# Five more own-token tiles in split halves: both C tiles, the first and last q tile, the first z tile

## The chip, the cores and the metric

The kernel runs on the eight cores of one Trainium2 chip, as one program per core with no exchange between cores. The metric is the device time of the slowest core in microseconds; lower is better.

## The reference, cut to what matters

One encoder layer is applied with the same weights to a batch of 256 tokens and one of 1024 tokens, D_MODEL = 1024. One projection of the normalised input feeds three branches and their gates:

```python
xn = rms_norm(x, p['norm_mix_g'])
proj = xn @ p['w_in']
q, k, v, gu, gv, z, xbc, dt_raw, gates = jnp.split(proj, ...)
y_a = window_attention(q, k, v, ...)      # 8 heads of 64, window 128
y_b = spatial_gating(gu, gv, ...)         # LN over gelu(gv), mixed over chunks of 128 tokens, times gelu(gu)
y_c = ssd_branch(z, xbc, dt_raw, ...)     # conv of 3 taps, silu, scans both ways, times silu(z)
gt = sigmoid(gates)
h = x + (gt[0]*(y_a @ w_up_attn) + gt[1]*(y_b @ w_up_gmlp) + gt[2]*(y_c @ w_up_ssd)) @ w_out
out = h + square(relu(rms_norm(h) @ w_ff1)) @ w_ff2
```

All of it is in float32. The last 256 columns of xbc are C, the matrix with which the scan's state is read out; the convolution over tokens needs one token more on either side of a core's own.

## The kernel before

Each core computes 172 tokens of its own (OWN) with a halo of 128 on either side (HALO = 428) and 600 further tokens of its sequence for the scan. Everything lies with features on partitions and tokens along the columns, so a product is a chain of eight steps (KD = 8) of a 128x128 weight tile against the columns of the tokens. The weights come in 146 tiles (TILES) in a fixed order, which is the program order on TensorE:

- 0 and 1 B, 2 to 9 x, 10 to 13 gv, 14 to 17 u, 18 and 19 C, 20 k, 21 v, 22 to 25 q, 26 to 33 z, 34 to 57 gates, then the late tiles (ab, c, out, ff1, ff2).

A tile is multiplied in one of three ways. `whole` (L415) is a float32 matmul of the raw tile, which runs as two instructions per step, each with its weight load. `products` (L419 to L421) splits weights and operand each into a high half in fp32r and the remainder, and runs three fp32r matmuls. `crossed` (L426, L428) does the same with two: the high weights against both halves of the operand side by side, and the low weights against the high half. It leaves two sums in the bank, columns 0 to 171 and 172 to 343, which must be added on the way out. Tiles in SPLIT have their weights split, tiles in PAIRED are own-token tiles that use `crossed`; before, these are u (14 to 17) and gate tiles 42 to 44 and 49 to 57. C, q, z and the other gate tiles are `whole`. The operand pair for `crossed` is xo_pair, made once from xo (172 tokens and a border column on either side) by L990 on ScalarE and L1384 on VectorE.

Splitting a tile's weights is the work of two other engines: `high_half` (L854) on ScalarE writes w_hi, `low_half` (L1181) on VectorE writes w_lo from w_raw and w_hi. Both have three slots (NPART = 3), so the high half of a split tile waits until the split tile three before it is done on TensorE. For `crossed` tiles ScalarE also copies the second sum out of the bank (`copy_cross`, L862, into `cross`), and VectorE adds it to the first (`add_cross`, L1418). For `whole` tiles VectorE only copies (L1427, or L1433 for C).

ScalarE and VectorE run one loop each over n. In step n they first take out tile n - 1 (`copy_cross` on ScalarE; the add or copy on VectorE), then make the halves of tile n + 2, and then do what is written for that n. The order of that is fixed by hand, and each engine works strictly through it. Near the change it is:

- n = 16: ScalarE copies the turned gv tokens into vt; n = 17: VectorE takes their mean into g_stat (g_mean, L1493), and ScalarE squares them (L1050, into `waste`); n = 18: the inverse root.
- n = 19 and 20: ScalarE does the middle tap of C's convolution (L1064), VectorE the two others (L1497, L1499) and the normalisation of vt. n = 21: silu of C (L1069).
- n = 22: VectorE's bounded decay sums (L1554); n = 23: ScalarE's sixteen exponentials of them (L1122), VectorE's four cb products (L1513); n = 23 and 24: yab, the mixed gv times u (L1519); n = 25: three long products (L1562, L1566).
- n = 26: ScalarE squares k and q (L1076, L1078) for the norms, after the last q tile (25) has been taken out.

TensorE (the loop that begins with `for n in range(NALL, FIRST["ab"])`) waits before a tile for its weights (`weights_ready`: the low half, or the load of a whole tile), and for its bank (`bank_free`). Tiles 10 to 17 alternate between two banks, the later ones rotate over three. The wait is on the count of tiles taken out (unit_read), which runs in tile order:

```python
def bank_free(pe, v):        # v = n - 10 for these tiles, THREE = 8
    ...
    elif v == THREE + 2:
        pe.wait_ge(state_read, KD // 2)
    else:
        pe.wait_ge(unit_read, v - (1 if v < THREE + 2 else 2))
```

Between the tiles TensorE does small work for the branches: `turn_gates` after 15, `c_times_b` (L554) and `mix(0)` (L544) after 22, `mix(1)` after 23, which waits for the first yab, `turn_values` after 24, `square_sums` (L570, L573) after 26, which waits for the squares of k and q, and from tile 28 on the scores.

SyncE loads the weight tiles in order into six slots of w_raw (NRAW = 6): the load of tile n waits until tile n - 6 is done with the slot, which for a split tile is its low half and for a whole tile the matmuls. Ahead of tile 26 it waits for tile 21 on TensorE and loads the bias rows and the edge mask of the attention (L388, L389).

Of the kernel before, what the change touches and what calls it, by code (L numbers as in the profile page):

```python
# [19 lines left out]
ALU = mybir.AluOpType  # L20
# [50 lines left out]
PAIRED = [*range(14, 18), *range(42, 45), *range(49, 58)]  # L71
# [7 lines left out]
def build_program():  # L79
# [12 lines left out]
    with ExitStack() as ctx:  # L92
# [25 lines left out]
        with ExitStack() as s0:  # L118
            cross, ff_t = sb("cross", [P, 2, OWN], F32, s0), sb("ff_t", [P, 2, OWN], F32, s0)
            sq_ring, sq_total, root2 = (sb("sq_ring", [P, 2, OWN], F32, s0), sb("sq_total", [P, OWN], F32, s0),  # L120
                                        sb("root2", [P, OWN], F32, s0))
            wdt, wdt_s = sb("wdt", [P, KD, 32], F32, s0), sb("wdt_s", [P, KD, 2, 32], F32R, s0)
        with ExitStack() as s0:
            b_hi1 = sb("b_hi1", [P, 2, NCTX, P], F32R, s0)
        pad_7 = sb("pad_7", [P, 2152])
# [29 lines left out]
        with ExitStack() as s2:  # L155
            kT, vT = sb("kT", [P, HALO], F32, s2), sb("vT", [P, HALO], F32, s2)
            gv, q = sb("gv", [P, G, GVW], F32, s2), sb("q", [P, G, OWN], F32, s2)
            with ExitStack() as s3:
# [13 lines left out]
                with ExitStack() as s4:  # L172
                    bias = sb("bias", [P, HEADS, 344], F32, s4)
                    S = sb("scores", [P, HEADS, KEYS], F32, s4)
                    edge_rows, probs_T = sb("edge_sb", [HPAD, 2, KEYS], F32, s4), sb("probs_T", [KB, 2, 3 * HALF], F32, s4)
                    v_tok, stat = sb("v_tok", [KB, 2, 3, P], F32, s4), sb("stat", [HALF, 2, 5, HEADS], F32, s4)
                    other = sb("other", [HALF, 8, HALF], F32, s4)
                    xo_pair = sb("xo_pair", [P, 2, KD, OWN], F32R, s4)
# [83 lines left out]
        def bank_of(n):  # L262
            return bank_at(place(n))
# [12 lines left out]
        def read_out(engine, n):  # L276

            engine.wait_ge(unit_read, place(n) + 1)

# [52 lines left out]
        with nc.Block() as block:  # L332
# [80 lines left out]
            def _(pe):  # L413
# [9 lines left out]
                def crossed(bank, n, k, x_both, first, last):  # L423

                    s = SPLIT[n] % NPART
                    pe.matmul(bank[:, 0:2 * OWN].rearrange("p (i t) -> p i t", i=2), w_hi[:, s, k], x_both, start=first, stop=False,  # L426
                              skip_group_check=True)
                    return pe.matmul(bank[:, 0:OWN], w_lo[:, s, k], x_both[:, 0], start=False, stop=last, skip_group_check=True)  # L428
# [298 lines left out]
                for n in range(NALL, FIRST["ab"]):  # L727
# [8 lines left out]
                    for k in range(KD):  # L736
# [6 lines left out]
                        elif n in PAIRED:  # L743
                            mm = crossed(bank, n, k, xo_pair[:, :, k], first, last)
                        elif kind == "C":
                            mm = whole(bank[:, 0:OWN + 2], n, k, xo[:, k], first, last)
                        else:
                            mm = whole(bank[:, 0:OWN], n, k, xo[:, k, 1:OWN + 1], first, last)
# [97 lines left out]
            def _(act):  # L846
# [9 lines left out]
                def copy_cross(n):  # L856
# [5 lines left out]
                    act.activation(cross[:, m % 2], bank_of(n)[:, OWN:2 * OWN], ACT.Identity).then_inc(b_copied, 1)  # L862
# [103 lines left out]
                for n in range(3, NALL + 5):  # L966
# [20 lines left out]
                    if n == 13:  # L987
                        act.wait_ge(rows_out, 48)
                        act.wait_ge(xo_ready, 4)
                        act.activation(xo_pair[:, 0], xo[:, :, 1:OWN + 1], ACT.Identity).then_inc(operand_high, 1)  # L990
# [176 lines left out]
            def _(dve):  # L1167
# [157 lines left out]
                for n in range(3, NALL + 5):  # L1325
# [56 lines left out]
                    if n == 13:  # L1382
                        dve.wait_ge(operand_high, len(OPERANDS) + 1)
                        dve.tensor_tensor(xo_pair[:, 1], xo[:, :, 1:OWN + 1], xo_pair[:, 0].bitcast(F32), ALU.subtract).then_inc(operand_low, 1)  # L1384
# [31 lines left out]
                def add_cross(n, to, counted):  # L1416
                    dve.wait_ge(b_copied, CROSSED.index(n) + 1)
                    dve.tensor_tensor(to, bank_of(n)[:, 0:OWN], cross[:, CROSSED.index(n) % 2], ALU.add).then_inc(counted, 1)  # L1418


                for n in range(NALL + 5, NTILES + 1):
                    kind, i = TILES[n - 1]
                    if n - 1 in PAIRED:
                        add_cross(n - 1, {"u": u, "gate": gates}[kind][:, i], unit_read)
# [6 lines left out]
                    elif kind == "C":  # L1431
                        tile_done(dve, n - 1)
                        dve.tensor_copy(c_raw[:, i], bank_of(n - 1)[:, 0:OWN + 2]).then_inc(unit_read, 1)  # L1433
# [319 lines left out]
```

## Time and profile before

| what | value |
|---|---|
| median of 3 runs (lowest, highest) | 530.2 us (529.84, 530.76) |
| time of the profiled execution | 529.8 us |
| its span on the slowest core (core 7) | 528.2 us |
| spans of the eight cores | 526.6 to 528.2 us |
| busy: PE, PEld, DVE, ACT, POOL | 517.6, 493.9, 357.8, 290.8, 74.9 us |
| moved by DMA | 92.33 MB, mean 175 GB/s |

PE is TensorE's matmuls and PEld its weight loads, DVE is VectorE, ACT is ScalarE, POOL is GpSimd, SP is SyncE; "SPq" is a DMA issue on SyncE's queue. Times of day are microseconds from the start of the span. A row of the timeline merges like instructions that follow each other and gives start, length, instruction, tile written and read, count, and, in brackets, the idle time before it with what ended it. A busy PE means that matmuls are in the pipe, which overlap; distances between starts say what a tile costs.

### The profile page before, as it was taken

Reading aid. Unit: us, or ns where it says so; the run is one execution under the profiler, and the core shown is the slowest. Engines: PE = TensorE matmul, PEld = TensorE weight load, DVE = VectorE, ACT = ScalarE, POOL = GpSimd, SP = SyncE. Lnnn points to the kernel's source line nnn. Section 1 sums busy time; section 2 is a strip of 40 time slices with the busy share of each in tenths; the row PEclk is TensorE's granted clock in tenths of the full one; section 3 lists DMA queues with packets and bytes.
Section 4 is the critical chain, followed back from the end, with each engine's and each line's share of the span. In section 5 each row is a group of like instructions: output and inputs, shape, how many; then the busy total and the mean of one; then the engine's idle time right before and its main releaser. Section 6 shows DMA issues by size and latency. Waiting matters only on the chain.

```text
span 528.2 us, 10871 instructions; the slowest of 8 cores (526.6 to 528.2 us)
## 1 busy us (share of the span) xinstructions
PE 517.6 (98%) x3622; PEld 493.9 (94%) x3622; DVE 357.8 (68%) x601; ACT 290.8 (55%) x505; POOL 74.9 (14%) x86
## 2 busy tenths in 40 slices
PE   6999999999999999999999999999999999999996
PEld 4979999999999999988989888999999999999996
DVE  3867697658556637668775556785479888776763
ACT  4956435443234484653839884452467777654542
POOL 0001000001000000000000023353244555300000
PEclk9999999999999999999999999999999999999998
DMA  7970113108007625965676731766688777776770
GB/s 187 302 256 2 41 45 119 42 1 161 1 1 215 224 68 153 287 232 205 211 192 234 258 129 51 234 209 241 230 273 261 239 240 246 259 244 234 248 204 15
DMA packets 29091, 92.33 MB, mean 175 GB/s; under 512 B 4291, under 2 KB 7939, under 8 KB 28652
## 3 DMA queue, kind: packets, MB, share of 16 engines
q1 hardware_dynamic: 28140, 87.26, 52.3%
q10 hardware_dynamic: 896, 4.37, 3.5%
q8 instruction: 30, 0.49, 0.5%
q14 instruction: 25, 0.20, 0.1%
HBM read 90.85 MB, written 2.86 MB: 177 GB/s over the span
## 4 chain that ended last, share of the span: by engine, by line
PE 93%; DMA 2%; ACT 2%; DVE 1%; SPq 1%; issue 1%; DVEq 0%; ACTq 0%
PE ps L426 25%; PE ps L415 19%; PE ps L428 10%; PE ps L419 8%; PE ps L420 8%; PE ps L421 8%; DMA w_raw<-in_w_tiles 2%; PE ps L466 1%; PE ps L611 1%; PE ps L585 1%; PE ps L483 1%; PE ps L631 1%; PE ps L484 1%; PE ps L485 1%; PE ps L626 1%; PE ps L597 1%
## 5 line engine op out<-in xcount | busy, mean ns | idle before, releaser
L1181 DVE TENSOR_TENSOR w_lo<-w_raw,w_hi 128x1024 fp32r<-128x1024 f32 x102 | 125.4, 1230 | 34.5 <-ACT w_hi L854 34.3
L854 ACT ACTIVATE w_hi<-w_raw 128x1024 fp32r<-128x1024 f32 x102 | 107.2, 1053 | 50.9 <-PE ps L421 26.6
L426 PE MATMUL ps<-hg,w_hi 128*128 128x344 f32 x256 | 69.7, 355 | 0.2 <-DVE ff_t L1418 0.2
L426 PE MATMUL ps<-hidden,w_hi 128*128 128x344 f32 x256 | 69.2, 353 | 0.0
L415 PEld LDWEIGHTS ps<-xo,w_raw 128*128 128x128 f32 x416 | 61.3, 189 | 3.4 <-issue 3.2
L415 PE MATMUL ps<-xo,w_raw 128*128 128x172 f32 (+1 forms) x416 | 64.1, 311 | 0.0
L428 PE MATMUL ps<-hg,w_lo 128*128 128x172 f32 x256 | 61.9, 242 | 0.0
L428 PE MATMUL ps<-hidden,w_lo 128*128 128x172 f32 x256 | 61.9, 242 | 0.0
L419 PE MATMUL ps<-xr,w_hi 128*128 128x300 f32 x160 | 48.6, 304 | 2.5 <-DVE xr L1252 2.5
L428 PEld LDWEIGHTS ps<-hg,w_lo 128*128 128x128 f32 x256 | 49.0, 191 | 0.0
L428 PEld LDWEIGHTS ps<-hidden,w_lo 128*128 128x128 f32 x256 | 48.9, 191 | 0.0
L426 PEld LDWEIGHTS ps<-hg,w_hi 128*128 128x128 f32 x256 | 48.1, 188 | 0.6 <-issue 0.5
L420 PE MATMUL ps<-xr,w_lo 128*128 128x300 f32 x160 | 48.2, 301 | 0.0
L421 PE MATMUL ps<-xr,w_hi 128*128 128x300 f32 x160 | 48.2, 301 | 0.0
L426 PEld LDWEIGHTS ps<-hidden,w_hi 128*128 128x128 f32 x256 | 48.1, 188 | 0.0
L419 PE MATMUL ps<-xh,w_hi 128*128 128x428 f32 (+1 forms) x128 | 45.7, 357 | 0.6 <-DVE xr L1252 0.3
L862 ACT ACTIVATE cross<-ps 128x172 f32<-128x172 f32 x64 | 19.8, 310 | 47.7 <-PE ps L428 47.7
L421 PE MATMUL ps<-xh,w_hi 128*128 128x428 f32 (+1 forms) x128 | 44.5, 348 | 0.0
L420 PE MATMUL ps<-xh,w_lo 128*128 128x428 f32 (+1 forms) x128 | 44.5, 347 | 0.0
L1638 POOL TENSOR_TENSOR hidden<-ff_t,hidden 128x172 fp32r<-128x172 f32 x32 | 35.0, 1093 | 35.2 <-ACT hidden L1164 35.2
L426 PE MATMUL ps<-xo_pair,w_hi 128*128 128x344 f32 x128 | 36.3, 358 | 0.5 <-DVE gates L1427 0.5
L419 PEld LDWEIGHTS ps<-xr,w_hi 128*128 128x128 f32 x160 | 30.2, 189 | 3.0 <-issue 2.8
(274 smaller groups left out, 1024.6 us busy)
## 6 DMA issues: line engine op xcount, KB each, us to landing
w_raw<-in_w_tiles SPq DMA_DIRECT2D x144, 512.0 KB, 4.8
decay<-s_ac_rows ACTq DMA_DIRECT2D x4, 516.0 KB, 6.9
s_bias_rows<-s_bias_row ACTq DMA_DIRECT2D x1, 2048.0 KB
stage<-in_x_T SPq DMA_DIRECT2D x3, 514.0 KB, 9.3
xin_more<-in_x_T SPq DMA_DIRECT2D x3, 514.0 KB, 10.4
grown<-s_ac_pairs SPq DMA_DIRECT2D x2, 688.0 KB, 9.5
w_mix_sb<-in_w_mix SPq DMA_DIRECT2D x1, 1032.0 KB, 11.0
bias<-s_bias_rows SPq DMA_DIRECT2D x1, 1026.0 KB, 8.3
```

Of the source, the lines that this page charges most:

```text
L415: return pe.matmul(out, w_raw[:, n % NRAW, k], x, start=first, stop=last)
L419: pe.matmul(out, w_hi[:, s, k], x_hi, start=first, stop=False)
L420: pe.matmul(out, w_lo[:, s, k], x_hi, start=False, stop=False)
L421: return pe.matmul(out, w_hi[:, s, k], x_lo, start=False, stop=last)
L426: pe.matmul(bank[:, 0:2 * OWN].rearrange("p (i t) -> p i t", i=2), w_hi[:, s, k], x_both, start=first, stop=False, skip_group_check=True)
L428: return pe.matmul(bank[:, 0:OWN], w_lo[:, s, k], x_both[:, 0], start=False, stop=last, skip_group_check=True)
L466: mm = pe.transpose(ps[:, M[t // 4], P * (t % 4):P * (t % 4 + 1)], src[:, start:start + P], IDENT)
L483: pe.matmul(out, b_hi[b][:, d, t], xw_hi[:, :, t], start=t == tiles[0], stop=False)
L854: act.activation(w_hi[:, m % NPART], w_raw[:, n % NRAW], ACT.Identity).then_inc(w_high, 1)
L862: act.activation(cross[:, m % 2], bank_of(n)[:, OWN:2 * OWN], ACT.Identity).then_inc(b_copied, 1)
L1181: dve.tensor_tensor(w_lo[:, s], w_raw[:, n % NRAW], w_hi[:, s].bitcast(F32), ALU.subtract).then_inc(w_low, 1)
L1638: pool.tensor_tensor(hidden[:, 1, i], ff_t[:, i % 2], hidden[:, 0, i].bitcast(F32), ALU.subtract).then_inc(hid_low, 1)
```

## The change

Tiles 18 and 19 (C), 22 and 25 (the first and last q tile) and 26 (the first z tile) join PAIRED and with it SPLIT. Their weights are now split by ScalarE and VectorE, they are multiplied by `crossed` in place of `whole`, and their two sums are added on the way out. For C the operand has its two border columns, so xo_pair, `cross` and the C tiles' two sums are 174 columns wide; the other tiles read columns 1 to 172 of the pair. A pad grows with `cross`.

```diff
-PAIRED = [*range(14, 18), *range(42, 45), *range(49, 58)]
+PAIRED = [*range(14, 20), 22, 25, 26, *range(42, 45), *range(49, 58)]
...
-            cross, ff_t = sb("cross", [P, 2, OWN], F32, s0), sb("ff_t", [P, 2, OWN], F32, s0)
+            cross, ff_t = sb("cross", [P, 2, OWN + 2], F32, s0), sb("ff_t", [P, 2, OWN], F32, s0)
...
-        pad_7 = sb("pad_7", [P, 2152])
+        pad_7 = sb("pad_7", [P, 2160])
...
-                    xo_pair = sb("xo_pair", [P, 2, KD, OWN], F32R, s4)
+                    xo_pair = sb("xo_pair", [P, 2, KD, OWN + 2], F32R, s4)
...
+        def width(n):
+            return OWN + 2 if TILES[n][0] == "C" else OWN
...
-                    s = SPLIT[n] % NPART
-                    pe.matmul(bank[:, 0:2 * OWN].rearrange("p (i t) -> p i t", i=2), w_hi[:, s, k], x_both, start=first, stop=False,
+                    s, w = SPLIT[n] % NPART, width(n)
+                    pe.matmul(bank[:, 0:2 * w].rearrange("p (i t) -> p i t", i=2), w_hi[:, s, k], x_both, start=first, stop=False,
                               skip_group_check=True)
-                    return pe.matmul(bank[:, 0:OWN], w_lo[:, s, k], x_both[:, 0], start=False, stop=last, skip_group_check=True)
+                    return pe.matmul(bank[:, 0:w], w_lo[:, s, k], x_both[:, 0], start=False, stop=last, skip_group_check=True)
...
-                            mm = crossed(bank, n, k, xo_pair[:, :, k], first, last)
-                        elif kind == "C":
-                            mm = whole(bank[:, 0:OWN + 2], n, k, xo[:, k], first, last)
+                            at = 0 if kind == "C" else 1
+                            mm = crossed(bank, n, k, xo_pair[:, :, k, at:at + width(n)], first, last)
...
-                    act.activation(cross[:, m % 2], bank_of(n)[:, OWN:2 * OWN], ACT.Identity).then_inc(b_copied, 1)
+                    act.activation(cross[:, m % 2, 0:width(n)], bank_of(n)[:, width(n):2 * width(n)], ACT.Identity).then_inc(b_copied, 1)
...
-                        act.activation(xo_pair[:, 0], xo[:, :, 1:OWN + 1], ACT.Identity).then_inc(operand_high, 1)
+                        act.activation(xo_pair[:, 0], xo[:], ACT.Identity).then_inc(operand_high, 1)
...
-                        dve.tensor_tensor(xo_pair[:, 1], xo[:, :, 1:OWN + 1], xo_pair[:, 0].bitcast(F32), ALU.subtract).then_inc(operand_low, 1)
+                        dve.tensor_tensor(xo_pair[:, 1], xo[:], xo_pair[:, 0].bitcast(F32), ALU.subtract).then_inc(operand_low, 1)
...
-                    dve.tensor_tensor(to, bank_of(n)[:, 0:OWN], cross[:, CROSSED.index(n) % 2], ALU.add).then_inc(counted, 1)
+                    dve.tensor_tensor(to, bank_of(n)[:, 0:width(n)], cross[:, CROSSED.index(n) % 2, 0:width(n)], ALU.add).then_inc(counted, 1)
...
-                        add_cross(n - 1, {"u": u, "gate": gates}[kind][:, i], unit_read)
+                        add_cross(n - 1, {"u": u, "C": c_raw, "q": q, "z": z, "gate": gates}[kind][:, i], unit_read)
...
-                    elif kind == "C":
-                        tile_done(dve, n - 1)
-                        dve.tensor_copy(c_raw[:, i], bank_of(n - 1)[:, 0:OWN + 2]).then_inc(unit_read, 1)
```

## Rows read from the trace of the kernel before

**Rows 1.** The page: busy time, granted clock in 40 slices, costliest groups.

```profile
PE 517.6 (98%) x3622; PEld 493.9 (94%) x3622; DVE 357.8 (68%) x601; ACT 290.8 (55%) x505; POOL 74.9 (14%) x86
...
PEclk9999999999999999999999999999999999999998
...
L1181 DVE TENSOR_TENSOR w_lo<-w_raw,w_hi 128x1024 fp32r<-128x1024 f32 x102 | 125.4, 1230 | 34.5 <-ACT w_hi L854 34.3
L854 ACT ACTIVATE w_hi<-w_raw 128x1024 fp32r<-128x1024 f32 x102 | 107.2, 1053 | 50.9 <-PE ps L421 26.6
```

**Rows 2.** Waits of PE over the span: us in total, times, longest.

```profile
PE ps L419 <- DVE xr L1252: 2.7, 2, 2.5
...
PE ps L426 <- DVE gates L1427: 0.5, 1, 0.5
```

**Rows 3.** Timeline of the weight loads, 193 to 198 us.

```profile
195.64 2.37 PEld L415 LDWEIGHTS ps<-xo,w_raw 128*128 128x128 f32 x16 [0.17 <-issue]
```

**Rows 4.** Timeline of VectorE, 191 to 223 us.

```profile
191.75 0.34 DVE L1418 TENSOR_TENSOR u<-ps,cross 128x172 f32<-128x172 f32 x1 [2.10 <-ACT cross L862]
192.00 0.16 DVE L1493 TENSOR_SCALAR g_stat<-g_stat 114x3 f32<-114x3 f32 x1
195.19 0.34 DVE L1418 TENSOR_TENSOR u<-ps,cross 128x172 f32<-128x172 f32 x1 [3.03 <-ACT cross L862]
...
205.01 0.33 DVE L1433 COPY c_raw<-ps 128x174 f32<-128x174 f32 x1
206.07 0.40 DVE L1497 SCALAR_TENSOR_TENSOR c_own<-c_raw,conv_wb_sb,c_own 128x172 f32<-128x172 f32 x1 [0.73 <-ACT c_own L1064]
...
213.65 0.50 DVE L1519 TENSOR_TENSOR yab<-ps,u 128x344 f32<-128x344 f32 x1
...
219.69 1.58 DVE L1562 TENSOR_TENSOR pairs<-pairs,cb 86x1376 f32<-86x1376 f32 x1
...
222.95 0.33 DVE L1427 COPY q<-ps 128x172 f32<-128x172 f32 x1
```

**Rows 5.** Timeline of ScalarE, 191 to 224 us.

```profile
191.33 0.31 ACT L862 ACTIVATE cross<-ps 128x172 f32<-128x172 f32 x1 [1.21 <-PE ps L428]
...
194.79 0.29 ACT L862 ACTIVATE cross<-ps 128x172 f32<-128x172 f32 x1
...
215.03 2.15 ACT L1122 ACTIVATE other<-other,seg_bias 86x86 f32<-86x86 f32 x8
...
223.37 0.78 ACT L1078 ACTIVATE scores<-q 128x688 f32<-128x688 f32 x1 [2.29 <-DVE q L1427]
```

**Rows 6.** Timeline of PE, 193 to 225 us.

```profile
193.17 5.11 PE L415 MATMUL ps<-xo,w_raw 128*128 128x174 f32 x32
197.99 0.48 PE L419 MATMUL ps<-xh,w_hi 128*128 128x428 f32 x1
...
207.46 2.50 PE L415 MATMUL ps<-xo,w_raw 128*128 128x172 f32 x16
...
215.07 1.92 PE L544 MATMUL ps<-w_mix_sb,vt 115*128 115x172 f32 x12
...
219.82 4.85 PE L415 MATMUL ps<-xo,w_raw 128*128 128x172 f32 x32
224.51 0.88 PE L570 MATMUL ps<-scores,masks_sb 128*128 128x428 f32 x2
```

**Rows 7.** Timeline of PE, 276 to 282 us: two split tiles lie between.

```profile
276.69 0.43 PE L426 MATMUL ps<-xo_pair,w_hi 128*128 128x344 f32 x1
...
281.07 9.56 PE L415 MATMUL ps<-xo,w_raw 128*128 128x172 f32 x64
```

**Rows 8.** Timeline of SyncE's queue, 208.7 to 209.2 us: tile 26's weights.

```profile
208.77 0.37 SPq L342 DMA_DIRECT2D w_raw<-in_w_tiles  x1
```

**Rows 9.** DMA issues, us to landing: tile 26 on core 7, then core 3.

```profile
w_raw<-in_w_tiles SPq DMA_DIRECT2D x1, 512.0 KB, 10.5
...
w_raw<-in_w_tiles SPq DMA_DIRECT2D x1, 512.0 KB, 8.5
```

## The prediction, on record before the changed kernel ran

> **What bounds the kernel now.** I read the page first. TensorE is busy for 98% of the span, the granted clock shows a 9 in all but the last of the forty slices, and VectorE (68%) and ScalarE (55%) are far from full [rows 1]. So a tile that costs TensorE less should shorten the kernel, as long as the other two engines hand it what it needs in time. The list of TensorE's waits says how rarely they do not: after the start only 0.5 us at one place that the profile names [rows 2]. That list does not show how near a wait is to happening. So I next laid the timelines of the three engines beside each other for the stretch in which the five tiles run, 190 to 227 us, and looked for the instruction on which TensorE's next tile hangs.
>
> The reader is to see three things there. First, the weight loads of tile 19 (the second C tile) start after 0.17 us of idle time on the load port [rows 3], at 195.64. The VectorE add that empties the bank of tile 17 ends at 195.19 + 0.34 = 195.53 [rows 4]. Tile 19 goes into that same bank (its wait is on the count of emptied units up to tile 17), so TensorE already waits here, by a hair. Second, that add hangs on a long chain: the mean g_mean on VectorE at 192.00 [rows 4], three squares on ScalarE, and only then the copy of tile 17's cross half at 194.79 [rows 5]. Third, behind tile 21 VectorE works with little room: the product yab that the second mixing matmul waits for ends at 213.65 + 0.50 = 214.15 [rows 4], and that matmul starts at 215.07 [rows 6].
>
> **The change part by part: TensorE.** A whole tile of 172 columns takes (224.51 - 219.82) / 2 = 2.35 us [rows 6], a split one (281.07 - 276.69) / 2 = 2.19 us [rows 7]: 0.155 us less. The two C tiles took 197.99 - 193.17 = 4.82 us with the 0.17 us of waiting in it [rows 3, 6], so 2.33 each; split, at 522 columns for 516, 2.19 x 522 / 516 = 2.22: 0.11 less. Five tiles: 3 x 0.155 + 2 x 0.11 = 0.7 us. That is the whole gain on this engine.
>
> A rule would give more. The Trainium skill, "TensorE: Matmul & The Clock Gate", section "Back-to-back issue gap", gives the distance between matmuls as columns / 2.4 ns plus 2.5 ns; a split step of 344 + 172 columns would by that be 220 ns, a split tile 1.76 us, and five tiles would save 2.9 us as an estimate from that page. The rows above show 2.19 us for the same tile, so the sum goes by the rows.
>
> **ScalarE and VectorE.** Each new split tile adds a high half on ScalarE (1.05 us), a low half on VectorE (1.23 us) [rows 1], and a copy of the cross half on ScalarE (0.31 us [rows 5]); the add on VectorE replaces a copy of the same length (0.34 against 0.33 [rows 4]). Neither engine is full, so what counts is where these stand in the two in-order streams. Operations of one engine overlap by 0.09 us (191.75 + 0.34 against 192.00), and ScalarE hands to VectorE in 0.11 us (191.33 + 0.31 against 191.75) [rows 4, 5].
>
> Halves of tile 18: hidden. ScalarE idled 1.21 us before 191.33 and VectorE 2.10 us before 191.75 [rows 4, 5]; 1.05 and 1.23 fit there. Without that cover they would come on top of place one. The wider operand pair (1392 elements for 1376, once on each of the two engines, before the first u tile) I set to nothing: 1.2% more of two operations is at most 0.03 us by the length of the low half [rows 1]. Weight loads that now wait for a low half in place of a finished tile start earlier, not later.
>
> Place one, tile 19. Its high half stands on ScalarE behind the cross copy at 191.33: it starts at 191.33 + 0.31 - 0.09 = 191.55 and ends at 192.60. Its low half stands on VectorE ahead of g_mean: 192.71 to 193.94. So g_mean starts at 193.85 in place of 192.00: 1.85 us late. Queued behind it are the three squares, the cross copy of tile 17, the add that empties its bank and tile 19 on TensorE, each 1.85 us later; its weights load at 197.49. TensorE is through with tile 18 at about 195.36, so it stands for some 2.1 us. Tile 20 starts 1.85 - 0.11 = 1.74 us late.
>
> Place two, the second mixing matmul. VectorE comes to the add of tile 19 later by 1.85 and by another 0.21, as the cross copy of tile 18 stands ahead of the ScalarE work it waits for: 205.01 + 2.06 = 207.07. The low half of tile 22 now stands between that add and the convolution taps: it ends at 207.07 + 0.34 - 0.09 + 1.23 = 208.55, and the tap that ran at 206.07 runs at 208.46, 2.39 us late (most of it was idle time there before). Behind it, the low half of tile 25 comes ahead of the four cb products and yab: 1.23 - 0.09 = 1.14 more, so yab runs at 213.65 + 3.53 = 217.18 and ends at 217.68. TensorE would be ready at 215.07 + 1.74 - 0.155 = 216.65 and starts at about 217.8: 1.1 us of waiting, in all 2.7 us late.
>
> Place three, the square sums. Tile 26's high half stands on ScalarE behind sixteen exponentials, whose end moves from 215.03 + 2.15 = 217.18 to 219.57 [rows 5]. Its weights are loaded by SyncE behind a wait for tile 21 and behind the bias table: issue 208.77 + 1.74 = 210.51, landing 10.5 us later [rows 8, 9], at 221.0. The whole tile could wait that long; the copy of its high half, which is wanted earlier, cannot. It runs to 222.06, the low half to 223.40, and VectorE has the second yab (0.50), a copy (0.33) and three long products (219.69 to 222.95, 3.26 us) before the add of tile 25: 223.31 + 0.41 + 0.24 + 3.26 = 227.22, 4.27 us late [rows 4]. ScalarE squares q after it: 223.37 + 4.27 = 227.64, plus 0.78, gives 228.42 [rows 5], and the square sums start at 228.5 in place of 224.51 [rows 6]: 4.0 us late. By itself TensorE would have come at 217.8 + 9.44 - 0.3 = 226.9. If the weights land before 219.57, as on another core, where they took 8.5 us [rows 9], all this is 1.45 us earlier and the square sums are 2.55 us late.
>
> After that no split tile is added, and every engine is late alike. TensorE stays full; the one wait that could give anything back is 0.5 us [rows 2], and it hangs on a VectorE copy that is late too.
>
> **The sum.** 529.8 (the profiled run) + 4.0 = 533.8; the median of the three runs shown is 0.4 above that run, so 534.2.
>
> **The rivals.** (a) The weights of tile 26 are there in time: two waits, 2.55 us, 530.2 + 2.55 = 532.75. For it: the 8.5 us row. Against: the slowest core of this profile, which sets the time, is the one with 10.5 us.
>
> (b) The copies stay hidden and only TensorE's 0.7 us shows: 529.5, within 0.2% of before (about what a measurement of this kernel can tell from no change). For it: both engines have idle time. Against: it needs g_mean not to be late, and it stands behind the low half in program order.
>
> (c) The other side: the new split tiles run at the rate of the wide products of tiles 20 and 21 and nothing waits. Those are 48 products of 428 columns in 207.46 - 197.99 = 9.47 us [rows 6], 0.46 ns a column; 516 columns in eight steps are then 1.90 us and 522 are 1.92, which saves 3 x 0.45 + 2 x 0.41 = 2.2 us: 528.0. Against it stands the 2.19 us of the split tiles themselves [rows 7]. It decides only where the add of tile 17 is done by about 195.4, that is with nothing added to a chain on which I count 1.85. The rule of the page named above points the same way and further, to 527.3.
>
> (d) TensorE's clock falls to its lower level after the new stand of 2 us. At 1.2 GHz in place of 2.4 tiles 20 and 21 (207.46 - 197.99 = 9.47 us [rows 6]) would at most double: up to 543. Against: waits of up to 2.5 us near the start left the granted clock at 9 tenths or more [rows 1, 2].
>
> **How the numbers follow.** Forecast (three waits, 533.3 to 535.5): 0.64. (a) 0.22, (b) 0.07, (c) 0.03, (d) 0.04. The likeliest gives 534.2. Bounds: 532.75 where the load is early; a load 1.3 us later than any seen gives 535.5; with a little below (a) for hand-overs the range is 532.3 to 535.5, which leaves out (b), (c), (d) and a tail of the forecast. Faster by over 0.2% is (c), 0.03; within 0.2% is (b), 0.07; the rest is slower, 0.90.
>
> **What the next profile would show.** Right: about 2 us of idle time ahead of tile 19's weight loads; a wait of the second mixing matmul on yab near 217 us; the square sums near 228.5, with a ScalarE wait on w_raw before tile 26's high half; afterwards the same distances as before. A split tile at 2.19 us. The forecast is wrong if g_mean still starts within 0.3 us of 192.0, if tile 19 waits for something other than the bank of tile 17, or if later stretches get shorter and give the delay back.

## The result, and the profile after

The changed kernel takes 535.83 us (median of four runs, 533.99 to 536.41); the kernel before, on the same chip, 530.39 us (529.84 to 530.76). The ratio is 1.0095, 95% interval 1.0079 to 1.011: about 5 us slower. Later, on another chip, the same pair gave 1.0111 (1.0091 to 1.0131). The forecast was 534.2 us with a range of 532.3 to 535.5: the direction is right, the median lies 1.6 us above the forecast and 0.3 us above the range. (The forecast builds on 530.2 for the kernel before; 1.0095 times that is 535.2.) The profiled execution took 533.99 us; its slowest core, core 2, has a span of 532.5 us against 528.2 before. On the chips used below some of the runs, and on the one where the kernel before took 543.24 us all, show a lower granted clock whatever the kernel, so times and ratios are of the other runs, or there of the least disturbed ones.

Three lines of the page of the changed kernel, busy time, granted clock and the costliest group of VectorE, answer to [rows 1]:

```profile
PE 517.1 (97%) x3622; PEld 493.1 (93%) x3622; DVE 363.4 (68%) x606; ACT 297.4 (56%) x515; POOL 74.4 (14%) x86
...
PEclk9999999999999999999999999999999999999999
...
L1183 DVE TENSOR_TENSOR w_lo<-w_raw,w_hi 128x1024 fp32r<-128x1024 f32 x107 | 131.4, 1228 | 38.5 <-ACT w_hi L856 37.9
```

TensorE is busy for 0.5 us less and VectorE for 5.6 us more, but the span is 4.3 us longer: the loss is waiting. The clock line of this core shows nothing, which will matter below. The waits of TensorE on core 2 (us in total, times, longest) answer to [rows 2]:

```profile
PE ps L422 <- DVE xr L1254: 2.4, 1, 2.4
PE ps L429 <- DVE u L1420: 2.1, 1, 2.1
PE ps L573 <- ACT scores L1080: 1.9, 1, 1.9
...
PE ps L547 <- DVE yab L1518: 0.7, 1, 0.7
```

The first stands near the start, as before; the other three are the three places of the prediction (line numbers differ from those before by up to three). The timeline of VectorE on core 2 answers to [rows 4]; the same work stands about 0.17 us later here than on the core shown before (the turned gates start at 187.75 us here and at 187.58 there):

```profile
192.87 1.23 DVE L1183 TENSOR_TENSOR w_lo<-w_raw,w_hi 128x1024 fp32r<-128x1024 f32 x1 [0.61 <-ACT w_hi L856]
194.01 0.16 DVE L1492 TENSOR_SCALAR g_stat<-g_stat 114x3 f32<-114x3 f32 x1
197.20 0.34 DVE L1420 TENSOR_TENSOR u<-ps,cross 128x172 f32<-128x172 f32 x1 [3.02 <-ACT cross L864]
...
208.61 0.39 DVE L1496 SCALAR_TENSOR_TENSOR c_own<-c_raw,conv_wb_sb,c_own 128x172 f32<-128x172 f32 x1
...
217.31 0.50 DVE L1518 TENSOR_TENSOR yab<-ps,u 128x344 f32<-128x344 f32 x1
...
227.70 0.33 DVE L1420 TENSOR_TENSOR q<-ps,cross 128x172 f32<-128x172 f32 x1
```

The low half of tile 19 at 192.87 now stands ahead of g_mean, which starts at 194.01; the add that empties tile 17's bank comes at 197.20. ScalarE on the same core answers to [rows 5]:

```profile
196.80 0.29 ACT L864 ACTIVATE cross<-ps 128x172 f32<-128x172 f32 x1
...
221.47 1.06 ACT L856 ACTIVATE w_hi<-w_raw 128x1024 fp32r<-128x1024 f32 x1 [1.77 <-DMA w_raw<-in_w_tiles]
...
228.12 0.78 ACT L1080 ACTIVATE scores<-q 128x688 f32<-128x688 f32 x1 [2.12 <-DVE q L1420]
```

Tile 26's high half waits 1.77 us for its weights, whose load took 10.7 us to land ([rows 9] had 10.5 and 8.5). And TensorE on core 2 answers to [rows 6]:

```profile
197.79 0.40 PE L429 MATMUL ps<-xo_pair,w_hi 128*128 128x348 f32 x1 [2.10 <-DVE u L1420]
...
200.02 0.39 PE L422 MATMUL ps<-xh,w_hi 128*128 128x428 f32 x1
...
217.96 2.00 PE L547 MATMUL ps<-w_mix_sb,vt 115*128 115x172 f32 x12 [0.68 <-DVE yab L1518]
...
229.15 0.96 PE L573 MATMUL ps<-scores,masks_sb 128*128 128x428 f32 x2 [1.93 <-ACT scores L1080]
```

To compare cores and kernels whose times do not start together, I count from the start of the turned gates (between tiles 15 and 16, ahead of all that changes). Before, all eight cores agree within 0.02 us: tile 20 starts at +10.41, c_times_b at +22.22, the square sums at +36.93. Core 2 after: +12.27, +24.06, +41.40, so 4.47 us late at the square sums.

Other cores of the same execution tell of something else. The granted clock in three stretches (last columns: clock, DMA share, GB/s) on core 0, and then on core 2:

```profile
core 0: us, PE busy (x) PEld busy (x) DVE busy (x) ACT busy (x) POOL busy (x), PEclk, DMA share, GB/s
195.00:197.50 2.50, 0.40 (x3) 0.21 (x3) 0.34 (x1) 2.41 (x6) 0.00 (x0) 1.00 0.50 182
197.50:200.00 2.50, 2.50 (x14) 2.50 (x15) 1.36 (x2) 2.47 (x7) 0.00 (x0) 0.69 0.00 0
200.00:202.50 2.50, 2.50 (x11) 2.41 (x10) 1.57 (x3) 2.47 (x3) 0.00 (x0) 0.63 0.04 9
...
core 2: us, PE busy (x) PEld busy (x) DVE busy (x) ACT busy (x) POOL busy (x), PEclk, DMA share, GB/s
195.00:197.50 2.50, 0.69 (x6) 0.47 (x4) 0.30 (x1) 2.32 (x7) 0.00 (x0) 1.00 0.59 210
197.50:200.00 2.50, 2.21 (x16) 2.24 (x17) 1.26 (x2) 2.47 (x6) 0.00 (x0) 1.00 0.00 0
```

Both stand 2.10 us at tile 19. Behind it core 2 keeps 1.00, that is 2.4 GHz, while core 0 spends part of five microseconds at 1.2 GHz (0.50). Four cores (0, 5, 6, 7) fall so, four do not. Those that fall start tile 20 at +13.2 to +13.8, c_times_b at +25.3 and the square sums at +41.2 to +42.3; the others +12.3, +24.1 to +24.2 and +39.6 to +41.4. The mean of a slice of 13 us on a page hides such a fall, and the page is of one core only, here one that kept its clock behind tile 19.

It hides a fall on this core too, near the start. Behind its wait of 2.4 us for xr, the first in the list above, core 2 shows:

```profile
10.00:12.00 2.00, 1.12 (x8) 1.15 (x9) 1.17 (x2) 1.19 (x2) 0.00 (x0) 1.00 1.01 309
12.00:14.00 2.00, 2.00 (x10) 1.93 (x9) 1.74 (x4) 1.34 (x5) 0.00 (x0) 0.59 0.95 326
14.00:16.00 2.00, 2.00 (x9) 1.93 (x8) 1.51 (x2) 2.00 (x4) 0.00 (x0) 0.56 1.07 389
```

So does core 3 after 2.7 us; cores 5, 6 and 7 wait 2.2 to 2.3 us there and keep 1.00. Core 2 comes to the turned gates last of the eight (187.75, the others 185.95 to 187.31), which is part of why it is the slowest. The three other runs of the changed kernel, which have no trace, took 535.3 to 536.4 us; their slowest cores had a mean granted clock of 0.989 to 0.994, core 2 here 0.996. A mean does not tell where the clock fell.

### The profile page after: what moved, and what is told of

The parts are those of the page before. It is cut to its first block, busy times and chain, and to the rows that moved or that the text cites. A ratio compares the mean times of both kernels' runs of the same rounds, so it can differ in the third digit from the quotient of the medians.

```text
span 532.5 us, 10916 instructions; the slowest of 8 cores (528.5 to 532.5 us)
## 1 busy us (share of the span) xinstructions
PE 517.1 (97%) x3622; PEld 493.1 (93%) x3622; DVE 363.4 (68%) x606; ACT 297.4 (56%) x515; POOL 74.4 (14%) x86
## 4 chain that ended last, share of the span: by engine, by line
PE 89%; DMA 3%; ACT 2%; DVE 2%; issue 2%; SPq 0%; POOL 0%; DVEq 0%; ACTq 0%; POOLq 0%
PE ps L429 24%; PE ps L418 16%; PE ps L431 10%; PE ps L422 9%; PE ps L424 8%; PE ps L423 8%; DMA w_raw<-in_w_tiles 2%; DMA stage<-in_x_T 1%; PE ps L469 1%; PE ps L614 1%; PE ps L588 1%; PE ps L634 1%; PE ps L486 1%; PE ps L487 1%; PE ps L488 1%
## 5 line engine op out<-in xcount | busy, mean ns | idle before, releaser
L1183 DVE TENSOR_TENSOR w_lo<-w_raw,w_hi 128x1024 fp32r<-128x1024 f32 x107 | 131.4, 1228 | 38.5 <-ACT w_hi L856 37.9
L856 ACT ACTIVATE w_hi<-w_raw 128x1024 fp32r<-128x1024 f32 x107 | 112.6, 1054 | 53.2 <-PE ps L424 26.4
L418 PEld LDWEIGHTS ps<-xo,w_raw 128*128 128x128 f32 x336 | 49.4, 189 | 3.3 <-issue 3.1
L418 PE MATMUL ps<-xo,w_raw 128*128 128x172 f32 x336 | 51.7, 311 | 0.0
L429 PE MATMUL ps<-xo_pair,w_hi 128*128 128x344 f32 (+1 forms) x168 | 47.4, 355 | 2.6 <-DVE u L1420 2.1
L864 ACT ACTIVATE cross<-ps 128x172 f32<-128x172 f32 (+1 forms) x69 | 21.4, 311 | 49.0 <-PE ps L431 48.7
L431 PE MATMUL ps<-xo_pair,w_lo 128*128 128x172 f32 (+1 forms) x168 | 40.8, 243 | 0.0
```

The costliest lines, as they stand in the source:

```text
L418: return pe.matmul(out, w_raw[:, n % NRAW, k], x, start=first, stop=last)
L429: pe.matmul(bank[:, 0:2 * w].rearrange("p (i t) -> p i t", i=2), w_hi[:, s, k], x_both, start=first, stop=False, skip_group_check=True)
L431: return pe.matmul(bank[:, 0:w], w_lo[:, s, k], x_both[:, 0], start=False, stop=last, skip_group_check=True)
L856: act.activation(w_hi[:, m % NPART], w_raw[:, n % NRAW], ACT.Identity).then_inc(w_high, 1)
L864: act.activation(cross[:, m % 2, 0:width(n)], bank_of(n)[:, width(n):2 * width(n)], ACT.Identity).then_inc(b_copied, 1)
L1183: dve.tensor_tensor(w_lo[:, s], w_raw[:, n % NRAW], w_hi[:, s].bitcast(F32), ALU.subtract).then_inc(w_low, 1)
```

## The experiments

All figures in us; offsets count from the turned gates as above. A core that "keeps" or "loses" its clock is one that shows 1.00, or less, in the five microseconds behind tile 19's wait.

**The two C tiles alone** (against the changed kernel, the other tiles go back):

```diff
-PAIRED = [*range(14, 20), 22, 25, 26, *range(42, 45), *range(49, 58)]
+PAIRED = [*range(14, 20), *range(42, 45), *range(49, 58)]
```

> Only the two C tiles (18, 19) are added to the split ones; 22, 25 and 26 stay whole. Theory of the waits alone: tile 19 waits some 2 us for the bank of tile 17, tile 20 comes 1.75 us late, the two later waits are not there: 1.75 us over the kernel before, +0.3%. Theory of waits and clock: the stand of 2 us also halves the granted clock for about 3 us on some of the cores, and the slowest core shows 2.9 to 3.4 us: +0.55 to +0.65%. Rival, the late load of tile 26's weights is the whole cost: no cost here, -0.05 to 0%.

532.77 against 530.45, ratio 1.0049 (1.0035 to 1.0062). On the four cores that keep their clock the square sums are 1.74 late (+38.67), which is the prediction's figure for place one to the hundredth (by chance so near: tile 20 itself is 1.86 late). On the four that lose it they are 3.3 late (+40.2). So the C tiles carry place one, and the clock costs 1.5 more on half the cores. Nothing but a later time passes from here to the later waits: no core waits at yab or at the square sums.

**g_mean ahead of the low half of tile 19** (the lines at n == 17 move up):

```diff
+                    if n == 17:
+                        dve.wait_ge(g_copied, NT)
+                        dve.tensor_scalar(g_stat[:, 1], g_stat[:, 0], -1.0 / E, None, ALU.mult).then_inc(g_mean, 1)
                     if n + 2 < NTILES:
                         low_half(n + 2)
...
-                    if n == 17:
-                        dve.wait_ge(g_copied, NT)
-                        dve.tensor_scalar(g_stat[:, 1], g_stat[:, 0], -1.0 / E, None, ALU.mult).then_inc(g_mean, 1)
```

> The whole change, but on VectorE g_mean stands ahead of the low half of tile 19 and not behind it; nothing else is moved. Theory of the waits alone: tile 19 waits about 0.5 us in place of 2.1, and the kernel is 1.5 us faster than the change: about +0.45% over the kernel before. Theory of waits and clock: the granted clock stays at 1.00 on every core around tile 19, and the kernel is 2.5 to 3 us faster than the change, +0.4 to +0.45%. Rival, the late load is the whole cost: as slow as the change, +0.95%.

532.59, ratio 1.0044 (1.0026 to 1.0062). TensorE's waits on core 6, the slowest:

```profile
PE ps L573 <- ACT scores L1080: 1.9, 1, 1.9
...
PE ps L547 <- DVE yab L1518: 0.7, 1, 0.7
PE ps L429 <- DVE u L1420: 0.5, 1, 0.5
```

The wait at tile 19 falls from 2.1 to 0.5 us, no core loses its clock there, and tile 20 starts at +10.65 to +10.72. Two of the three places are left, as the prediction has them, and about half of the loss. Part of that half is clock again: core 6 loses it behind its 1.85 us at the square sums (0.75 from 226 to 228 us, 0.50 from 228 to 230) and takes 304.4 us from there to the end, the other seven 302.9 to 303.4.

**The stand at tile 19 filled with work.** Six more float32 products into a free bank, of no use to the output, behind tile 18:

```diff
+                    if n == 18:
+                        pe.wait_ge(g_copied, NT)
+                        for _ in range(6):
+                            pe.matmul(ps[:, A[0], 0:OWN], IDENT, xo[:, 0, 1:OWN + 1], start=True, stop=True)
```

> The whole change, and in the stand between tiles 18 and 19 TensorE runs six extra float32 matmuls of 172 columns (1.85 us) into a bank that nobody reads. Theory of the waits alone: the extra work lies inside the wait, tile 19 starts when it did, and the time is that of the change, +0.95%. Theory of waits and clock: the granted clock stays at 1.00 on all cores from 195 to 202 us, and the kernel is 0.5 to 1.5 us faster than the change although it does more: +0.7 to +0.85%. Rival, the late load is the whole cost: no difference from the change.

534.34, ratio 1.007 (1.0055 to 1.0086). The clock stays at 1.00 behind tile 19 on all eight cores, and all start tile 20 at +12.26 or +12.27: that TensorE idles, not that it is late, takes the clock. By the ratios the kernel is only some 1.3 us faster than the change (1.0095), and the intervals just overlap. The reason shows on its slowest core, 6, at the third place, where TensorE waits 2.6 us ahead of the square sums:

```profile
core 6: us, PE busy (x) PEld busy (x) DVE busy (x) ACT busy (x) POOL busy (x), PEclk, DMA share, GB/s
...
226.00:228.00 2.00, 0.20 (x2) 0.00 (x0) 1.90 (x4) 0.27 (x1) 0.00 (x0) 0.98 0.77 279
228.00:230.00 2.00, 1.24 (x2) 0.84 (x3) 2.00 (x3) 0.71 (x2) 0.00 (x0) 0.50 0.04 16
230.00:232.00 2.00, 2.00 (x4) 1.01 (x3) 0.25 (x2) 0.00 (x0) 0.00 (x0) 0.50 0.00 0
232.00:234.00 2.00, 2.00 (x7) 1.72 (x6) 0.00 (x0) 1.08 (x3) 0.00 (x0) 0.50 0.00 0
```

There the clock falls too. On this core the stretch from the square sums to the end takes 305.64 us, on the other seven 302.8 to 303.1: 2.6 to 2.9 us for one fall.

**The stand alone, without any new split tile** (the kernel before; three products into a scratch tile make g_mean late):

```diff
...
                     if n == 17:
                         dve.wait_ge(g_copied, NT)
+                        for t in range(NT):
+                            if t:
+                                dve.wait_ge(g_again, t)
+                            dve.scalar_tensor_tensor(waste[:, 0:384], vt[0:ST, t, 0:384], g_stat[:, 0, t:t + 1], vt[0:ST, t, 0:384], ALU.add, ALU.mult).then_inc(g_again, 1)
+                        dve.wait_ge(g_again, NT)
```

> The kernel before with no tile more in split halves: VectorE only does three idle products into a scratch tile ahead of g_mean, so that g_mean is about 2 us late. If the stand of TensorE itself is what lowers the granted clock, about half of the cores show 0.5 to 0.8 in the 5 us behind it, tile 20 at +12.9 to +13.9 us there and at +12.3 to +12.5 on the others (before +10.41), and the kernel takes 532.2 to 533.5 us. If it is the new split tiles that lower the clock, it stays at 1.00 on all cores, tile 20 comes at about +12.4 everywhere, and the kernel takes 532.2 to 532.6.

533.70 against 530.79, ratio 1.0055 (1.0042 to 1.0069). Tile 19 (whole here) and the first product of tile 20, on core 1 and then on core 0:

```profile
197.31 2.61 PE L416 MATMUL ps<-xo,w_raw 128*128 128x174 f32 x16 [2.11 <-DVE u L1419]
199.63 0.48 PE L420 MATMUL ps<-xh,w_hi 128*128 128x428 f32 x1
...
198.12 4.28 PE L416 MATMUL ps<-xo,w_raw 128*128 128x174 f32 x16 [2.11 <-DVE u L1419]
202.11 0.48 PE L420 MATMUL ps<-xh,w_hi 128*128 128x428 f32 x1
```

The same tile after the same 2.11 us of waiting takes 2.32 us from start to start on one core and 3.99 on the other. The clock is 1.00 on cores 1 and 3 and falls on six, and it stays a loss: +39.1 against +40.7 to +40.8 at the square sums. The cause is the stand; the split tiles are not needed for it. What decides which core falls these runs do not tell.

**Tile 26's load ahead of the wait for tile 21 and of the bias table** (the load, not the tables, goes first):

```diff
-                    if n == FIRST["q"] + 4:
+                    if n == FIRST["q"] + 5:
```

> The whole change, but SyncE issues the load of tile 26's weights ahead of the wait for tile 21 and ahead of the bias table, not behind them. Theory of waits and clock: the wait before the square sums is gone, the wait at tile 19 and its clock loss stay. On cores that keep the clock the square sums are 2.6 to 2.8 us late (two waits), on cores that lose it the wait for yab is swallowed and they are 2.8 to 3.1 us late; the kernel 2.6 to 3.1 us over the one before, +0.5 to +0.6%, some 2 us less than the change. Rival, the late load is the whole cost: no slower than before, -0.1 to 0%.

Ratio 1.0025 (1.0003 to 1.0046), on the chip where the kernel before took 543.24; little rests on it. Once more on another chip, beside the change itself:

> Only the load of tile 26's weights is taken ahead of the wait for tile 21 and of the bias table. If the late load makes the third wait, the square sums come at +39.6 us on cores that keep their clock (before +36.9, so 2.7 us late), and the kernel takes 533.0 to 534.0 us, 1 to 2 us less than the changed kernel of this call. If the third wait comes from the exponentials ahead of the high half in ScalarE's order, the square sums stay at +41 and the time at that of the changed kernel.

533.11, ratio 1.0045 (1.0029 to 1.0061). On the cores that keep their clock (2 to 6) the square sums come at +39.63, 2.70 late, and wait for nothing there; on those that lose it +40.6. The third place is the late load.

> The changed kernel once more, as the measure for the other kernels of this call. My theory has three waits (tile 19 on g_mean's chain, the second mixing matmul on yab, the square sums on the q squares) and adds that TensorE's granted clock falls on some cores behind the first wait: 535.0 us (+4 to +5.5 us over the kernel before), the wait at tile 19 about 2.1 us on every core, the granted clock of the next 3 us at 0.5 to 0.8 on some cores and 1.00 on others, the square sums +39.5 to +42.3 us behind the turned gates in place of +36.9. The rival 'the waits alone do it' has the clock at 1.00 on all cores.

Ratio 1.0111 (1.0091 to 1.0131), so by the difference of the ratios that one load is worth some 3.5 us here (the intervals leave 1.6 to 5.4). That is more than the 1.45 that the prediction gave it, and the traces show clock in it: six cores lost it behind tile 19 (three did in the run with the load first), which makes tile 21 and with it the load of tile 26 later, so that their square sums come at +40.6 to +43.2; and two of these (1 and 2) lose it a second time. Core 2 there, at the square sums:

```profile
core 2: us, PE busy (x) PEld busy (x) DVE busy (x) ACT busy (x) POOL busy (x), PEclk, DMA share, GB/s
...
227.00:229.00 2.00, 0.13 (x1) 0.16 (x1) 2.00 (x3) 0.98 (x2) 0.00 (x0) 0.93 0.64 252
229.00:231.00 2.00, 2.00 (x3) 1.01 (x4) 1.36 (x3) 0.00 (x0) 0.00 (x0) 0.50 0.00 0
231.00:233.00 2.00, 2.00 (x8) 1.43 (x7) 0.00 (x0) 0.30 (x1) 0.00 (x0) 0.72 0.00 0
```

From the square sums to the end these two take 304.4 and 304.5 us, the other six 302.8 to 303.1.

**The q and z tiles alone** (22, 25 and 26; C whole as before):

> Only tiles 22, 25 and 26 are added to the split ones; the C tiles stay whole. Theory of waits and clock: no new wait at tile 19, granted clock 1.00 around it on all cores; the second mixing matmul waits 0.5 to 0.8 us for yab, and the square sums come 0.6 us late where tile 26's weights land 8.5 us after their issue and 2.3 us late where they take 10.5; the slowest core about 2 us over the kernel before, +0.3 to +0.45%. Rival, the late load is the whole cost: the same time, and no wait at the mixing matmul.

Ratio 1.002 (0.9987 to 1.0054), on the chip of 543.24: not to be told from no change. By the trace tile 20 is not late on six cores (+10.42), and the waits at yab (0.67, on two cores) and at the square sums (0.8 to 2.6, on five) are there without the C tiles. So places two and three do not need place one; what they cost in time by themselves this run leaves open.

**The wider buffers alone** (operand pair and cross copy at 174 columns, the pad; no tile more in split halves):

> The kernel before with only the wider buffers of the change (operand pair, cross copy and C tiles' width, the pad), and no tile more in split halves. The stretch behind the square sums is 302.8 to 303.4 us in the changed kernel, 303.5 to 304.1 before. If the wider buffers shorten it (operands at other places in memory), it is 302.8 to 303.2 us here and the kernel takes 529.7 us, 0.7 less than before; if the new tiles do, or the operation of VectorE behind them, it stays at 303.7 and the kernel at the time of before.

529.59 against 530.79, ratio 0.9983 (0.9974 to 0.9992): by the ratio 0.9 us faster (0.4 to 1.4), with the square sums where they were (+36.92). What the trace shows of it, 0.4 us, lies behind them, in the feed-forward tiles. The 344-column products of the first of these, 350 to 450 us (count, busy us, mean ns), in the kernel with the late g_mean, which has the buffers of before:

```profile
L427 PE MATMUL ps<-hg,w_hi 128*128 128x344 f32 x224 | 61.1, 355 | 0.2 <-DVE ff_t L1419 0.2
```

and in the kernel with only the wider buffers:

```profile
L429 PE MATMUL ps<-hg,w_hi 128*128 128x344 f32 x234 | 63.4, 352 | 0.3 <-DVE ff_t L1422 0.3
```

Three nanoseconds a step. Counted from the square sums, the first product behind these tiles starts after 229.5 us on all eight cores, and after 229.9 on all eight of the kernel before and of the one with the late g_mean. The changed kernel shows 352 as well. Where the rest of the 0.9 us lies, if it is there, is not shown. Why another place of the operands in memory makes the step shorter I did not test.

**All five tiles split, the work moved out of the way.** g_mean as above; the third square behind the cross copy of tile 17; tile 26's load as above and its high half ahead of the exponentials; the low halves of 25 and 26 behind the first yab:

```diff
-                        for t in range(NT):
+                    if n in (17, 18):
+                        for t in ((0, 1), (2,))[n - 17]:
                             if t:
                                 act.wait_ge(g_sq, t)
...
-                    if n + 2 < NTILES:
+                    if n + 2 < NTILES and n != 24:
                         high_half(n + 2)
+                    if n == 23:
+                        high_half(26)
...
-                    if n + 2 < NTILES:
+                    if n + 2 < NTILES and n not in (23, 24):
                         low_half(n + 2)
...
+                        if n == 23:
+                            low_half(25)
+                            low_half(26)
```

> The whole change with the five split tiles, and only the places of work moved: g_mean ahead of the low half of tile 19; the third square of vt behind the cross copy of tile 17; tile 26's weights loaded ahead of the bias table and its high half made ahead of the exponentials; the low halves of tiles 25 and 26 behind the first yab. Theory of waits and clock: no wait over 0.4 us is left between tiles 18 and the square sums, the granted clock stays at 1.00, and of TensorE's 0.7 us some is seen: the kernel is between 0.6 us faster and 0.2 us slower than before, -0.1 to +0.05%. Rival, the added work of the two engines costs wherever it stands: +0.5% or more.

> All five tiles split, with the work that stood in the way moved: g_mean ahead of tile 19's low half, the third square behind the cross copy of tile 17, tile 26's load ahead of the bias table and its high half ahead of the exponentials, the low halves of 25 and 26 behind the first yab. If the price of the change is only the order of the two helping engines, nothing of the 5 us is left: square sums +36.96 us (before 36.93), granted clock 1.00, 529.9 to 530.9 us, the same as before within 0.2 per cent. If split tiles cost something beyond waits, it stays above 531.5.

Ratios 0.996 (0.9933 to 0.9987, on the chip of 543.24) and 0.9984 (0.9972 to 0.9996). The second is what the wider buffers give by themselves (0.9983), so as far as can be told the five tiles in this order neither gain nor lose. The three waits are gone, the clock is 1.00 on every core around them, and the square sums come at +36.96 to +37.07. One new wait, 0.4 us at c_times_b on silu of C, has taken the gain up to there:

```profile
PE ps L557 <- ACT c_own L1074: 0.4, 1, 0.4
```

**That wait taken away too:** the last steps of the layer norm behind the taps of both C tiles, and the first yab ahead of the four cb products.

```diff
-                    if n in (19, 20):
+                    if n == 20:
                         dve.wait_ge(g_root, 1)
                         dve.wait_ge(mix_in, 48)
-                        mine = ((0, 1), (2,))[n - 19]
+                        mine = range(NT)
...
```

> As the one before, and the last wait taken away too: the layer norm's last steps on VectorE behind the convolution taps of both C tiles, so that silu of C is not late for c_times_b, and the first yab ahead of the four cb products. If that 0.4 us wait and the 0.24 us gap ahead of tile 22 are what ate TensorE's gain, c_times_b comes at +21.6 to +21.7 us (before 22.2), the square sums at +36.3 (before 36.9), and the kernel takes about 529.8 us, 0.6 us less than before. If a next wait takes it (the second mixing matmul on yab, tile 26 on its low half), the square sums stay near +36.9 and the time is that of the kernel before.

Ratio 0.9955 (0.9936 to 0.9975): 527.8 to 528.6 us against 529.8 to 530.8. TensorE on core 6 of it, whose turned gates start at 187.31:

```profile
197.27 0.39 PE L422 MATMUL ps<-xh,w_hi 128*128 128x428 f32 x1
...
208.75 1.33 PE L557 MATMUL ps<-c_own,b_own 128*86 128x172 f32 x8
...
214.01 1.92 PE L547 MATMUL ps<-w_mix_sb,vt 115*128 115x172 f32 x12
...
223.35 0.96 PE L573 MATMUL ps<-scores,masks_sb 128*128 128x428 f32 x2
```

No bracket, no wait: tile 20 at +9.96, c_times_b at +21.44, the square sums at +36.04, 0.89 earlier than before. That is the 0.7 us which the prediction gave TensorE, and the 0.17 us of waiting ahead of tile 19 [rows 3]. Of the 2.4 us that the ratio stands for (1.3 to 3.4), 0.9 lies here, and the wider buffers gave 0.9 by themselves, of which the trace shows 0.4. It is faster than the kernel before and the changed one.

## Why the prediction was right and where it failed

**TensorE's gain: right in its sum.** 0.7 us, measured 0.89 with the old wait in it, once nothing stands in the way. Its parts lie elsewhere: up to c_times_b the gain is 0.78 where the prediction's steps and the old wait give 0.55, and behind it 0.11 where they give 0.31. The rule of the Trainium skill, "TensorE: Matmul & The Clock Gate", section "Back-to-back issue gap", which that section gives for an isolated matmul, would have a split step of 344 + 172 columns at 220 ns. The trace does not agree: the split tiles of the changed kernel and of the last one run at 0.27 us a step, so its estimate of 2.9 us was rightly left out of the sum.

**Place one: right.** g_mean forecast at 193.85, that is 194.02 in core 2's times, measured 194.01; tile 20 forecast 1.74 late, measured 1.86; with the C tiles alone the square sums are 1.74 late.

**Place two: right in place and total, too large as a wait.** yab ran at 217.31 (forecast 217.18, plus 0.17), but TensorE waited 0.68 for it, not 1.1. It came later itself: c_times_b starts at 211.81 where the forecast's steps give 211.55, behind a silu of C that the late taps had put off to 210.87 (the likely reason; in the kernel with the work moved, where TensorE stands longer here, the profile names silu). The total of 2.7 holds: +39.63 against +36.93 on every core that waits no more.

**Place three: right.** The late weights hold up the high half for 1.77 us, and the square sums are 4.47 late on core 2 (forecast 4.0). The high half starts 0.30 later than forecast (221.47 for 221.17 on this core's times), as its load took 10.7 us in place of 10.5 and handing over takes time; the hand-over from the last squares to the square sums takes 0.25 in place of 0.08. Five of the eight cores wait for these weights, core 2 and the four that lost their clock. On the other three the load came early, and the square sums are 2.70 to 2.75 late, the prediction's rival (a).

**The step that failed: rival (d).** The prediction set aside that TensorE's clock might fall after the stand of 2 us (chance 0.04, price "up to 543"), on the ground that earlier waits of up to 2.5 us had left the clock up [rows 1, 2]. It falls on three to six of the eight cores in each of the five profiles in which that stand is left empty (leaving out the chip of 543.24), in one of them without any new tile. The price is smaller than the "up to" and the chance far larger: 1.67 us at tile 20 in the cleanest pair. Where tile 26's load is early, 1.0 of it is left at the square sums (+40.6 against +39.63), as the wait for yab swallows the rest; where it is not, the later tile 21 makes the load later too. A second fall at the square sums costs some 1 to 3 us more on some cores. As the slowest of eight cores sets the time, half of the cores is enough. The forecast of 534.2 is met by the one run whose slowest core is known to have kept its clock behind tile 19 (533.99), and that is partly luck: this core came late to the turned gates after its fall near the start, and core 6, which fell behind tile 19, is only 0.5 us shorter. The three other runs lie 1.3 to 2.4 above; that it is the clock there too is likely from their lower means, but they have no trace.

The ground was too narrow. In the trace of before only cores 3 and 7 wait as long as 2 us near the start (2.0 and 2.5), and both happened to keep 1.00. In the profile of the changed kernel the same wait is followed by a fall on cores 2 and 3, as shown above, and in other profiles after as little as 1.9 us.

There was a sign in the trace of before. The clock's row in [rows 1] ends with an 8, which I passed over as the end. There, on core 7, TensorE's last product has ended before 524:

```profile
523.00:524.00 1.00, 0.68 (x6) 0.47 (x4) 0.00 (x0) 0.17 (x1) 0.00 (x0) 1.00 0.00 0
524.00:525.00 1.00, 0.00 (x0) 0.00 (x0) 0.34 (x1) 0.14 (x1) 0.00 (x0) 1.00 0.00 0
525.00:526.00 1.00, 0.00 (x0) 0.00 (x0) 0.68 (x2) 0.00 (x0) 0.00 (x0) 0.77 0.02 8
526.00:527.00 1.00, 0.00 (x0) 0.00 (x0) 0.00 (x0) 0.00 (x0) 0.00 (x0) 0.50 0.23 75
```

With TensorE idle since 523.7 the clock is down for part of the slice from 525 to 526. On core 4 it is still at 1.00 in that slice, though its last product ended 0.2 us earlier, and on cores 0 and 2 in the next slice too. Both halves of the finding are there: a TensorE that stands can lose its clock within some 2 us, and it does so later on other cores. A wait that kept its clock on one core says nothing of the next.

**A term that was missed.** "Afterwards the same distances as before" is not quite so: the wider operand buffers give back 0.3 to 0.4 us in the feed-forward tiles, part of the 0.9 us that they gain by themselves. It makes the change look better than its waits, and hides part of what the clock cost.

## What to carry to other kernels

Price a new wait of TensorE twice: by its length, and by what a fall of the granted clock behind it costs, and take the worse where the slowest of several cores counts. Look for such a fall core by core in stretches of a few microseconds, and at the end of the trace of before, where the engine always stands. And cheaper products do not help while the in-order engines that prepare them put the preparation ahead of what the next product waits for: with the same five tiles and the order changed, 5 us lost became 2 us gained, of which 0.9 lies in the stretch of these tiles.

## What the runs showed of the hardware that was not expected

After the same stand of 2.11 us, in one execution, the granted clock fell to 0.50 on six cores and stayed at 1.00 on two; a whole tile of 174 columns then took 3.99 in place of 2.32 us. After 1.85 to 2.6 us at the square sums it fell on some cores, and after 2.4 to 2.6 us there it stayed on others; near the start it fell on two cores behind the same wait that three kept it through. Six products in the stand kept it up on all eight.

Buffers a few columns wider, with the same instructions, took the 344-column product of the first feed-forward tiles from 355 to 352 ns, and the kernel from 530.79 to 529.59 us (0.9 us by the ratio).
